# A two-layer diffusion backbone on eight cores: a post-norm's two sums apart, a norm step inside each mixer chunk, two outputs first in the mixers' projections

**Trace summary.** The page is one execution under the profiler, slowest core; times in us unless marked ns, Lnnn a source line. Parts: engine busy times, 40 slices in busy tenths (PEclk is TensorE's granted clock), DMA queues, the critical chain, the costliest instruction groups (busy, mean ns, idle before and its releaser), DMA issues.

```text
span 1558.2 us, 21811 instructions; the slowest of 8 cores (1553.0 to 1558.2 us)
## 1 busy us (share of the span) xinstructions
PE 1428.0 (92%) x8144; PEld 667.7 (43%) x8144; DVE 1045.9 (67%) x1078; ACT 655.3 (42%) x724; POOL 484.2 (31%) x379
## 2 busy tenths in 40 slices
PE   0477989889999999999999999999999999999994
PEld 0234544454444444444444444444444444444441
DVE  0126853476877687999623876877999525999547
ACT  0234478883444333555411333234555313444323
POOL 1013702212444532344422004004434322344431
PEclk9989989979999999999999999999999999999997
DMA  9975626796454643545655435434445643666793
GB/s 180 217 171 100 103 35 110 112 153 155 76 81 71 103 71 54 78 73 81 94 78 80 75 50 93 74 54 69 72 77 81 99 65 57 112 114 117 111 166 109
DMA packets 39767, 150.77 MB, mean 97 GB/s; under 512 B 5360, under 2 KB 7920, under 8 KB 39408
## 3 DMA queue, kind: packets, MB, share of 16 engines
q0 software_dynamic: 29584, 124.14, 51.1%
q1 hardware_dynamic: 10080, 25.24, 5.3%
HBM read 264.05 MB, written 9.44 MB: 176 GB/s over the span
## 4 chain that ended last, share of the span: by engine, by line
PE 76%; DVE 10%; ACT 4%; issue 3%; DMA 3%; SPq 3%; DVEq 0%; ACTq 0%
PE psall L375 76%; DVE convr L1011 3%; DMA x<-xT 3%; ACT convr L765 3%; SPq L1599 2%; DVE x L1011 2%; DVE convr L1014 1%; ACT x L765 1%; DVE actr L1011 1%; DVE convr L1120 1%; DVE x L1014 1%; DVE convr L1020 0%; ACT rstd L765 0%; DVE rstd L1014 0%; PE psall L629 0%
## 5 line engine op out<-in xcount | busy, mean ns | idle before, releaser
L375 PE MATMUL psall<-h,slot 128*128 128x512 bf16 x3840 | 845.3, 380 | 6.0 <-DVE convr L1011 2.5
L375 PEld LDWEIGHTS psall<-h,slot 128*128 128x128 bf16 x3840 | 373.1, 98 | 453.3 <-issue 16.0
L1014 DVE SCALAR_TENSOR_TENSOR convr<-psall,vec,convr 128x1023 f32<-128x1023 f32 (+1 forms) x352 | 447.4, 1279 | 72.9 <-ACT convr L765 53.3
L375 PE MATMUL psall<-actr,slot 128*128 128x512 bf16 x1664 | 360.8, 379 | 3.7 <-DVE actr L1011 3.7
L765 ACT ACTIVATE convr<-psall,vec 128x1024 f32<-128x1024 f32 x176 | 196.1, 1114 | 302.3 <-POOL actr L1495 176.0
L375 PEld LDWEIGHTS psall<-actr,slot 128*128 128x128 bf16 x1664 | 162.7, 98 | 200.5 <-issue 4.7
L1014 DVE SCALAR_TENSOR_TENSOR x<-psall,dv,x 128x1024 f32<-128x1024 f32 (+1 forms) x80 | 85.3, 1068 | 210.4 <-PE psall L375 210.4
L1495 POOL TENSOR_TENSOR actr<-convr 128x1024 bf16<-128x1024 f32 x88 | 208.5, 2369 | 9.0 <-ACT convr L765 5.4
L765 ACT ACTIVATE convr<-x 128x1024 f32<-128x1024 f32 (+1 forms) x72 | 69.2, 962 | 275.3 <-DVE x L1014 262.1
L1486 POOL DMA_DIRECT2D slot<-w_up x88 | 51.5, 585 | 391.0 <-PE psall L375 370.6
L1011 DVE TENSOR_TENSOR x<-x,rstd 128x1024 f32<-128x1024 f32 (+1 forms) x144 | 168.1, 1174 | 4.3
(11 more groups left out here) (76 smaller groups left out, 663.8 us busy)
## 6 DMA issues: line engine op xcount, KB each, us to landing
slot<-w_up POOLq DMA_DIRECT2D x88, 512.0 KB, 6.0
slot<-w_down POOLq DMA_DIRECT2D x40, 704.0 KB, 7.7
slot<-w_ada POOLq DMA_DIRECT2D x32, 768.0 KB, 9.9
x<-xT SPq DMA_DIRECT2D x24, 512.0 KB, 29.5
slot<-w_conv POOLq DMA_DIRECT2D x16, 768.0 KB, 7.9
slot<-w_out POOLq DMA_DIRECT2D x16, 512.0 KB, 6.0
yT<-x SPq DMA_DIRECT2D x8, 512.0 KB, 4.0
yT<-x SPq DMA_DIRECT2D x16, 256.0 KB, 2.1
```

Of the source, the lines that this page charges most:

```text
L375: return pe.e.matmul(*a, **k)
L1014: return dve.e.scalar_tensor_tensor(out=out, in0=in0, scalar=scalar, in1=in1, op0=op0, op1=op1)
```

**Old kernel.**

| | before |
|---|---|
| median of 3 runs | 1558.64 us (1557.7 to 1560.13) |
| profiled execution: its time | 1559.79 us |
| its span on the slowest core | 1558.2 us |
| TensorE busy (PE) | 1428.0 us, 92% |
| VectorE busy (DVE) | 1045.9 us, 67% |
| ScalarE busy (ACT) | 655.3 us, 42% |
| GpSimd busy (POOL) | 484.2 us, 31% |
| chain that ended last | PE 76%, DVE 10%, ACT 4% |

**Task.**

```python
def layer_norm(x, g, b):
    mu = jnp.mean(x, axis=-1, keepdims=True)
    xc = x - mu
    var = jnp.mean(xc * xc, axis=-1, keepdims=True)
    return xc * lax.rsqrt(var + EPS) * g + b

def conv3_centred(x, w):
    xp = jnp.pad(x, ((0, 0), (1, 1), (0, 0)))
    return xp[:, :-2] * w[0] + xp[:, 1:-1] * w[1] + xp[:, 2:] * w[2]

def conv_mixer(h, w_in, conv_w, w_out):               # 1024 -> 3 x 1024 -> 1024
    bg, cg, xin = jnp.split(h @ w_in, 3, axis=-1)
    return (bg * conv3_centred(cg * xin, conv_w)) @ w_out

def conv_ffn(h, w_up, conv_w, w_down):                # 1024 -> 2 x 2816 -> 1024
    u = conv3_centred(h @ w_up, conv_w)
    a, g = jnp.split(u, 2, axis=-1)
    return (jax.nn.silu(g) * a) @ w_down

# layer 0: [Fourier mixer || attention] -> conv_ffn;  layer 1: conv_mixer -> conv_ffn
# after every sub-layer: x <- layer_norm(ALPHA * x + gate * out, g, b)
# into the next one:     h  = x * (1 + scale) + shift
```

**Patch.** The two sums of a post-norm become two functions. The first (zab, banks of the mean) is issued where both were; the second (sab, banks of the mean square) is issued halfway through the next output of an up projection or a mixer, and right behind the first elsewhere. The mean's banks are free after the negated mean is stored, the others after the variance. ScalarE squares the mean once the first sum is there, and VectorE waits for the second between the negated mean and the variance. In the conv mixer one of the three norm steps of a chunk moves on VectorE between the first product and the outer taps, from the second chunk on. The conv mixers' projections begin with two outputs over seven chunks of the contraction each, and then add the eighth to both; before, only the first output was split so.

```diff
@@ -365,6 +365,7 @@
     def tensor_program(pe):
         turn = Turns()
         owed = None
+        owed_squares = None
 
         def claim(banks, *events):
             for b in banks:
@@ -488,26 +489,40 @@
                     transposes(1, 6)
             transposes(1, 7)
 
-        def stats(l, h, which, b):
+        def mean_sums(l, h, which, b):
 
             n = blocks_of(l, h, which)[b][1]
-            s1, s2 = st_out(l, h, which, b)
-            claim([4 + b, 6 + b] if n == 512 else [4, 5, 6, 7], ("var", l, h, which, b))
+            s1 = st_out(l, h, which, b)[0]
+            claim([4 + b] if n == 512 else [4, 5], ("nmean", l, h, which, b))
             pe.wait_ge("cbf")
             pe.wait_ge("zab", l, h, which, b)
             for t in range(0, n, 512):
-                mm(s1[:, t:t + 512], onesD, zab[:, t:t + 512], start=True, stop=True)
+                ins = mm(s1[:, t:t + 512], onesD, zab[:, t:t + 512], start=True, stop=True)
+            ins.then_inc(*C.inc("pe_done", "st1", l, h, which, b))
+
+        def square_sums(l, h, which, b):
+
+            n = blocks_of(l, h, which)[b][1]
+            s2 = st_out(l, h, which, b)[1]
+            claim([6 + b] if n == 512 else [6, 7], ("var", l, h, which, b))
             pe.wait_ge("sab", l, h, which, b)
             for t in range(0, n, 512):
                 ins = mm(s2[:, t:t + 512], onesD, sab[:, t:t + 512], start=True, stop=True)
             ins.then_inc(*C.inc("pe_done", "st", l, h, which, b))
 
-        def stats_owed():
-
-            nonlocal owed
+        def mean_owed():
+
+            nonlocal owed, owed_squares
             if owed is not None:
-                stats(*owed)
-                owed = None
+                mean_sums(*owed)
+                owed, owed_squares = None, owed
+
+        def squares_owed():
+
+            nonlocal owed_squares
+            if owed_squares is not None:
+                square_sums(*owed_squares)
+                owed_squares = None
 
         def project(l, h, which, nK, late):
 
@@ -515,8 +530,10 @@
             for b, (t0, n) in enumerate(blocks_of(l, h, which)):
                 if (l, h, which, b) == LAST + (0,):
                     first_two()
+                if (l, which) == (1, "mix"):
+                    first_two_mix(h)
                 for d in range(8):
-                    if (l, h, which, b) == LAST + (0,) and d < 2:
+                    if ((l, h, which, b) == LAST + (0,) or (l, which) == (1, "mix")) and d < 2:
                         continue
                     if n == 512:
                         claim([d % 4], ("z", l, h, which, b, d))
@@ -551,7 +568,8 @@
                                 ins = mm(out[:, t:t + 512], w[:, w0 + 128 * kc:w0 + 128 * kc + 128],
                                          src[:, kc, t0 + t:t0 + t + 512], start=kc == 0, stop=kc == nK - 1)
                     ins.then_inc(*C.inc("pe_done", "pr", l, h, which, b, d))
-                    stats_owed()
+                    mean_owed()
+                    squares_owed()
                     if d == 7:
                         owed = (l, h, which, b)
 
@@ -568,7 +586,24 @@
                                  start=kc == 0, stop=kc == NHC - 1)
                     if k1 == NHC:
                         ins.then_inc(*C.inc("pe_done", "pr", *LAST, 0, d))
-            stats_owed()
+            mean_owed()
+            squares_owed()
+
+        def first_two_mix(h):
+
+            w = wslot("wo", 1, h, 0)
+            for k0, k1 in ((0, 7), (7, 8)):
+                for d in range(2):
+                    if k0 == 0:
+                        claim([2 * d, 2 * d + 1], ("z", 1, h, "mix", 0, d))
+                    pe.wait_ge("w", "wo", 1, h, 0)
+                    for t in range(0, T, 512):
+                        for kc in range(k0, k1):
+                            pe.wait_ge("cact", h, kc)
+                            ins = mm(pair(d)[:, t:t + 512], w[:, 1024 * d + 128 * kc:1024 * d + 128 * kc + 128],
+                                     actT[:, kc, t:t + 512], start=kc == 0, stop=kc == 7)
+                    if k1 == 8:
+                        ins.then_inc(*C.inc("pe_done", "pr", 1, h, "mix", 0, d))
 
         def scores(h, u, p):
             npair = 1 if h == 0 else 12
@@ -711,8 +746,10 @@
                             pe.wait_ge("h", 0, h, "ffn", 0, k)
                             ins = mm(pair(p)[:, t:t + 512], w[:, k, part * 128:(part + 1) * 128],
                                      hh[h][:, k, t:t + 512], start=k == 0, stop=k == 7)
+                        if t == 0:
+                            squares_owed()
                     ins.then_inc(*C.inc("pe_done", "wc", h, c, part))
-                    stats_owed()
+                    mean_owed()
 
         def ffn_up(l, h):
             for c in range(NHC):
@@ -880,7 +920,7 @@
             K = (l, h, which, b)
             t0, n = blocks_of(l, h, which)[b]
             rs = rstd_sb[:, t0:t0 + n]
-            act.wait_ge("st", *K)
+            act.wait_ge("st1", *K)
             act.wait_ge("n", *norm_before(K), 7)
             activate(rs, st_out(l, h, which, b)[0], AF.Square).then_inc(*C.inc("act_done", "m2", *K))
             yield
@@ -1236,6 +1276,7 @@
             dve.wait_ge("m2", *K)
             dve.wait_ge("n", *norm_before(K), 7)
             ts(nm, s1, -1.0, None, ALU.mult, ALU.bypass).then_inc(*C.inc("dve_done", "nmean", *K))
+            dve.wait_ge("st", *K)
             stt(rs, rs, -1.0, s2).then_inc(*C.inc("dve_done", "var", *K))
             yield
             dve.wait_ge("rstd", *K)
@@ -1400,6 +1441,8 @@
                 dve.wait_ge("wc", h, c, 0)
                 dve.wait_ge("xb", h, c)
                 tt(u, pair(wc_pair(c, 0)), y, ALU.mult).then_inc(*C.inc("dve_done", "u", h, c))
+                if c > 0:
+                    step(norm)
                 dve.wait_ge("cmid", h, c)
                 y0, u0 = taps_of(y, u, h, True)
                 stt(y0, u0, w[0], y0).then_inc(*C.inc("dve_done", "ctap0", h, c))
@@ -1409,7 +1452,7 @@
                 dve.wait_ge("ctap2", h, c)
                 dve.wait_ge("wc", h, c, 2)
                 tt(actT[:, c, :], pair(wc_pair(c, 2)), y, ALU.mult).then_inc(*C.inc("dve_done", "cact", h, c))
-                for _ in range(3):
+                for _ in range(2 if c > 0 else 3):
                     step(norm)
             drain(norm)
 
```

**Outcome.** Run time went down by 0.7%.

| | before | after |
|---|---|---|
| median | 1558.64 us | 1548.92 us |
| ratio of the times, 95% interval | | 0.993 (0.9914 to 0.9945) |
| profiled execution: spans of the eight cores | 1553.0 to 1558.2 us | 1541.8 to 1546.6 us |
| PE busy | 1428.0 us | 1427.4 us |
| DVE busy | 1045.9 us | 1044.5 us |

The kernel became 9.7 us faster with the same work: the engines are busy as long as before, and the chain that ended last runs over VectorE half as much. One of five executions of the kernel before (1812 us) and two of five after the change (1749 and 1754 us) were slower, the latter two with the cores of one die at a mean granted clock of 0.84 to 0.85, and all medians and profiles here are of the others. L376, L805, L1051, L1054 and L1057 are, after the change, the helpers that were L375, L765, L1011, L1014 and L1017; in the kernels of the experiments they stand a few lines off.

The account below looks back on a forecast made before the run. TensorE was taken to bound the kernel from 614 us on, so only its idle time could be won: boundaries 2.5, mixers 6.4 and tail 0.8 sum to 9.7 us, giving 1548.9 us, range 1546.3 to 1552.3.

Parts of the forecast that it names:

- the two outputs first: Mixers' projections: two outputs over seven chunks cover the 1.87 us wait; third output idles 1.1 us for its bank.
- the tail: End of the kernel: ScalarE's square no longer waits for the second sum, whose addition takes 0.70 us; gain 0.8 us.
- The first step: From 614 us to the last projection's end: TensorE bounds, only its idle time can be won; floor 0.216 us a matmul.
- The boundaries: Where owed sums start: TensorE's waits for the squares' addition and the variance's banks vanish; 2.5 us over three FFN stretches.
- The drift: Mixer chunks: VectorE needs 11.5 us against TensorE's 10.4; a norm operation in its 1.34 us gap makes them TensorE-bound.
- The rival: Mixer chunks: addition plus output scaling in the gap, near 2 us, delays taps and banks; about 1562 us, chance of slower 0.02.

**Why the prediction was right in its sum, and which terms were off.**

The prediction gave 1548.9 us, from 9.7 us of TensorE's waits taken away; the kernel took 1548.92 us against 1558.64, ratio 0.993 (0.9914 to 0.9945). In the trace, where the noise of the first 537 us can be left out, the gain is 9.93 us: 3.07 in the three FFN stretches, 6.08 in the two mixers with their projections, 0.78 in the tail. That forecast and median agree within 0.1 us is luck: the executions behind each median spread by 1 to 4 us, and terms that were off by up to 1 us in either direction cancelled. The mechanisms were right; one term, the two outputs first, was mis-sized by more than half.

The main cause: TensorE was the bound, and it stood idle only where VectorE and ScalarE brought a norm or a mixer chunk too late. The change takes these waits away by the order of the work and by freeing banks earlier. With nothing changed but one of the three norm steps of a mixer chunk, put into the 1.34 us in which VectorE waits for ScalarE's centre tap, the kernel took 1554.85 us, and each mixer with its projection fell from 115.8 to 113.9. With nothing changed but the norm's two sums, issued apart and their banks freed apart, it took 1552.21 us. Added up by trace, the step gives 3.78 us in the mixers, the sums apart 1.69 there on top (113.90 to 113.06 each) and 3.07 in the FFNs, the two outputs 0.61, the tail 0.78: 9.9 us.

Point by point:

- The first step: only TensorE's idle time can be won, and its floor is 0.216 us a matmul. Right. 516 matmuls a mixer with its projection make 111.4 us, and when after the change the projections' outputs also went round three pairs of PSUM banks in place of two, no wait of TensorE was left from 600 to 1500 us and each mixer took 111.37 us, 0.2158 a matmul. The Trainium skill, in "TensorE: Matmul & The Clock Gate", section "Wait — 56ns, not 53.3ns?", has 215.7 ns from start to start at 512 columns on the 2.4 GHz level; by the granted clock of 1.00 in these stretches, the trace agrees.
- The boundaries: both waits there vanish, 2.5 us in three FFN stretches. The mechanism was right, the size 0.6 us short: the stretches gained 0.96, 1.16 and 0.95 us. The prediction took the excess over a rounded floor; the waits themselves, read from start to start of matmuls, were 0.42 for the squares' addition and 0.54 for the variance in the first, and 0.47 and 0.69 in the second. That the sums stand apart, that half an output lies between them and that the mean's banks come free earlier was changed together, so what each brought alone is not shown.
- The drift: a norm step in VectorE's gap makes the chunk TensorE-bound, so that VectorE no longer falls behind. Right. From first product to first product a chunk took 11.4 to 11.6 us before, 10.36 after. The two waits inside each mixer, 0.46 and 1.08 us in the first, went with it, and the wait ahead of the projection lost 0.33 us; that is the 1.9 us a mixer of the step alone, where the forecast had 1.6. With the sums apart and no step the waits inside a mixer stayed, so an earlier norm doesn't do it.
- The rival, that a step of an addition and an output scaling, near 2 us, delays the taps and the kernel becomes slower: it does delay them, and costs nothing. After the change such a step of 1.22 and 0.81 us stands behind a first product, ScalarE's tap is done at 894.31, the outer taps begin 0.5 us later, at 894.84, and no wait of TensorE follows between the chunks. The timeline of core 4 after the change:

```profile
891.85 1.22 DVE L1051 TENSOR_TENSOR convr<-psall,convr 128x1024 f32<-128x1024 f32 x1 [0.49 <-ACT convr L805]
892.99 1.22 DVE L1051 TENSOR_TENSOR x<-x,rstd 128x1024 f32<-128x1024 f32 x1
893.16 1.15 ACT L805 ACTIVATE convr<-convr,vec 128x1024 f32<-128x1024 f32 x1 [1.42 <-DVE convr L1051]
894.12 0.81 DVE L1057 TENSOR_SCALAR x<-x,vec 128x1024 f32<-128x1024 f32 x1
...
894.84 2.66 DVE L1054 SCALAR_TENSOR_TENSOR convr<-convr,vec 128x1020 f32<-128x1020 f32 x2
```

- The two outputs first: they cover the 1.87 us wait for a mixer's last product ahead of the projection, at the price of a new one of 1.1 us for the banks that the first residual operation frees. This is the term that was mis-sized. With the projection beginning with one output again, and the rest of the change kept, that wait was 1.52 us of idle time: the norm step had cut it before the two outputs came to it, since the last chunk but one no longer held up VectorE. The new wait measured 1.22 us of idle time, and 1.38 as a delay from start to start. Of the predicted net gain of 0.8 us a mixer, 0.30 was there: with one output first again a mixer took 113.06 us against 112.76. The first half of the error is a wait counted whole for a part that had only its rest to take. The second half is the handing over of the banks. The third output could be issued 0.65 us after the first output's last matmul (three issues of 0.216), but the residual operation begins 0.49 us after that matmul, takes 1.28, and the next matmul starts 0.26 behind its end: 2.03 less 0.65 is 1.38. The prediction's own figures, 1.28 less the 0.43 between the two outputs' ends, leave 0.25 of its 1.1 us for all of that. This term was 1.0 us too large over both mixers; the FFN stretches with 0.6 us more than forecast, and the step with 1.9 us a mixer where 1.6 was counted for the drift, made it good.
- The tail: it gains 0.8 us. Right: 0.78 as the median of the cores, and 1.0 on the two cores shown here. ScalarE's square waits for the first sum only. Its chain (start, us, what) after the change:

```profile
1525.34 0.76 DVE x L1054
...
1526.27 0.70 DVE convr L1051
...
1527.10 0.39 PE psall L376
...
1527.58 0.61 ACT rstd L805
```

In the kernel before:

```profile
1535.98 0.76 DVE x L1014
...
1539.19 0.61 ACT rstd L765
```

The square starts 2.24 us after the last residual operation's start, where it was 3.21 us. The addition at 1526.27 is the one ahead of the mean's sum; the squares' addition stands behind it, in the timeline of the same core:

```profile
1527.04 0.69 DVE L1051 TENSOR_TENSOR convr<-convr 128x512 bf16<-128x512 f32 x1
1527.10 0.38 PE L376 MATMUL psall<-convr,cbfs 128*128 128x512 bf16 x1 [1.87 <-DVE convr L1051]
...
1527.88 0.38 PE L376 MATMUL psall<-convr,cbfs 128*128 128x512 bf16 x1 [0.40 <-DVE convr L1051]
```

It now runs beside the mean's sum, and the square (1527.58) has begun when the second sum is issued at 1527.88; the variance still waits for both.

What stays open: the medians of the total differ by 9.7 us and the profiled spans by 11.6, the stretches by 9.9. The rest lies in the first 537 us, where the program is the same (the 77 us behind them took 76.77 us in both kernels), and no run here was made to explain it.

**What to carry to other kernels.**

Where one engine is the bound, price its floor from the longest unbroken row of the chain, subtract it stage by stage, and list the waits one by one from start to start: each wait has one cause, and two parts of a change that aim at the same wait can't both be paid for it. A helper engine that paces a loop can be cured by order alone when it has a gap in which it waits for another engine: put work there that is free of that wait. Splitting outputs so that a late operand is covered makes them end together, and the next output then waits for the first one's evacuation; rotate over one more set of banks, which here was worth 1.38 us at each of two places, more than four times what the split itself brought (0.30). What three pairs would bring with one output first was not measured.

**What the runs showed of the hardware.**

In the profiled executions TensorE ran on all eight cores at a granted clock of 1.00 through some 900 us of almost unbroken 128x512 matmuls, and 516 of them took 111.37 us on every core alike once no wait was left. Two things were not expected in this size: most stretches of 111 to 230 us repeat within 0.03 us between cores, and at most 0.16 us apart, so that waits of 0.3 us can be told apart in a single execution, while the first 537 us spread by some 5 us between the cores of one run; and the time from a first output's last matmul to the next use of its banks was some 2.0 us (0.5 us until the residual operation starts, 1.5 us until the next matmul starts), of which the operation itself is 1.28 us.
